# One transformer-like layer on eight cores: two more weight buffers, a first tile in five pieces, later sums, gains at the fold, a tail in halves

## The chip, the cores and the metric

The kernel runs on all 8 cores of one Trainium2 chip. Each core computes 64 of the 512 tokens of one layer to the end. The metric is the device time of the slowest core in microseconds. Names of engines: PE is TensorE, ACT is ScalarE, DVE is VectorE, POOL is GpSimd, SP is SyncE, whose queue issues the transfers.

## The reference

```python
h = x
h = h + 0.5 * swiglu_ffn(rms_norm(h, ffn1_norm), ffn1_w_gu, ffn1_w_down)      # 1024 -> 2 x 2816 -> 1024
h = h + hybrid_mixer(rms_norm(h, mix_norm), cos, sin, w_in, conv_w, ..., w_out)
h = h + memory_cross_attention(rms_norm(h, xattn_norm), rms_norm(mem, mem_norm), w_xq, w_xkv, w_xo)
h = h + 0.5 * swiglu_ffn(rms_norm(h, ffn2_norm), ffn2_w_gu, ffn2_w_down)
return rms_norm(h, final_norm)

# hybrid_mixer: half of the channels a gated causal depthwise conv of 31 taps, then layer norm and silu,
# half a differential attention of 4 heads (two softmaxes, the second times lam subtracted), then w_out
# memory_cross_attention: 4 heads of 256 over 256 memory tokens
```

All arrays are fp32; the sequence has 512 tokens, d_model is 1024.

## The kernel before

The weights are cut into 97 tiles of 128 x 2048 numbers (1 MB). A list `PLAN` gives their order: 22 `gu1` tiles of the first feed-forward with 12 `down1` between them, then two each of `conv_g`, `conv_a`, `q`, `k`, `v`, four each of `out`, `xq`, `xk`, `xv`, `xo`, then 22 `gu2` and 11 `down2`. Every engine walks through `PLAN` in this order, and each has its own program written out by hand: `use` is that of PE, `after` that of ACT and of DVE. Semaphores order them. An engine runs its instructions strictly in the order written.

Up to the keys and values all 512 tokens are computed on each core. There a matmul is made of three on split numbers: ACT rounds a weight tile to `w_hi` (`hi_part`, L471), DVE subtracts to get `w_lo` (`low_part`, L835), and PE multiplies hi by hi, lo by hi and hi by lo (L1233 to L1235). `ISSUED` says in which turn ACT and DVE do this for which tile ahead. The first two tiles come in four pieces of two chunks, each with the two chunks of x that it meets (`first_hi`, `first_lo`, `load_piece`). A chunk is 128 of the 1024 channels. Before the first piece PE runs 28 matmuls on ones (`keep_busy`).

The first norm is applied late: PE multiplies the unnormed x, ACT squares it, POOL adds the squares to `ss`, PE sums them (`token_sums`, L1284), ACT takes the root, DVE puts the inverse on a diagonal `sq` (L865), and PE spreads it over the partitions (`spread`, L1291). The second norm does the same between the tiles `conv_g` and `k`.

From `out` on a core computes its own 64 tokens only, with the raw fp32 tile as the moving operand (`own_tile`, L1261, which calls L1240). Each tile is four matmuls of 128x512. Even and odd chunks go to the two halves of the partitions; the result of a unit is copied out of PSUM (`copy_rows`, ACT for even units, L509, DVE for odd ones, L937), and PE adds and turns the halves (`fold_rows`, L1254, with L1251 and L1252). After the folds of `out` and `xo` DVE adds the residual and multiplies by the next gain (`add_own`, L939, `own_gain`, L949), and PE waits for this before `xq` and `gu2`.

In the cross attention the first score pair goes from PE to DVE (`x_maximum`), ACT (`x_exps`), DVE (`x_fold`, L985, which makes `xfold`) and back to PE (`x_turn`).

The tiles land in 9 ring slots and, as memory comes free, in 13 more buffers (`RAW_BUFFERS`; the function `allot` gives a tile the buffer that has been free longest). SP issues the transfers in the order of `PLAN`, each once the tile before it in the same buffer is used.

Of the kernel before, what the change touches and what calls it, by code (L numbers as in the profile page):

```python
# [22 lines left out]
ALU = mybir.AluOpType  # L23
# [6 lines left out]
P = 128  # L30
# [62 lines left out]

MIXED_BANK = (4, 5, 6, 7, 0, 1, 2, 3)
# [15 lines left out]
SLOTS = 9  # L110
HI_BUFS = 3
WARM_UP = 28
FIRST = 4

PIECES = 2 * FIRST - 1
# [66 lines left out]
ISSUED = [[n + 2] if n + 2 < AT["conv_g", 0] else [] for n in range(N_TILES)]  # L182

# [12 lines left out]
def hybrid_layer(nc, xT, memT, mem, positions, columns, constants, weights, out):  # L196
    base = (nc.sbuf_base + 63) // 64 * 64

    with ExitStack() as ctx:
# [17 lines left out]
        o_r = at("o_r", H + 17 * KB, [P, HEADS, OWN])  # L217
# [5 lines left out]
        v = at("v", TR, [P, TT, CONV])  # L223
        xk, mem_sqs = at("xk", TR, [P, DC, XH * OWN]), at("mem_sqs", TR, [P, MT, D])
# [10 lines left out]
        gained = at("gained", E + 4 * KB, [P, DC, OWN])  # L235
        squares = at("squares", E + 6 * KB, [P, DC, OWN])
# [24 lines left out]
        q_rows, q_raw = at("q_rows", top[0], [P, T]), at("q_raw", top[0] + 2 * KB, [P, HEADS, OWN])  # L261
        aT = more("aT", [P, HEADS, TT, OWN])
# [5 lines left out]
        pos_i = at("pos_i", top[0], [1, T], I32)  # L268
        op_b = more("op_b", [P, DC, OWN])
        u_win = more("u_win", [P, CC, CW])  # L270
        sq_parts, own_r = at("sq_parts", top[0], [P, 2, OWN]), at("own_r", top[0] + 512, [P, OWN])
        conv_y = more("conv_y", [P, CC, OWN])
        ln_r = more("ln_r", [P, OWN])
# [5 lines left out]
        raw_at += [0, 16 * KB, 24 * KB, H, H + 8 * KB, norms_at, TR + 8 * KB, ring, TR, 8 * KB]  # L279
# [26 lines left out]
        w_first = [[sem(f"w_first{n}_{p}") for p in range(FIRST - 1)] for n in range(2)]  # L306
        w_hi_act, w_lo_dve, w_used = sem("w_hi_act"), sem("w_lo_dve"), sem("w_used")
        x_landed = [sem(f"x_landed{c}") for c in range(FIRST)]
# [7 lines left out]
        chunk_squared = sem("chunk_squared")  # L316
# [17 lines left out]
        o_sq_done, o_stat, o_std, o_scaled = map(sem, ("o_sq_done", "o_stat", "o_std", "o_scaled"))  # L334
        own_added, own_gained, own_sq, own_parts, own_stat, own_std = map(sem, (
# [11 lines left out]
        y_done = sem("y_done")  # L347
# [44 lines left out]
        def first_piece(p):  # L392

            return slice(p * TILE // FIRST, (p + 1) * TILE // FIRST)

        def piece_landed(n, p):

            return w_first[n][p] if p < FIRST - 1 else w_landed[n]
# [11 lines left out]
        def _(sp):  # L410
            def load(n):
# [18 lines left out]
                elif s == SLOTS + 9:  # L430

                    sp.wait_ge(own_copied, 1)
                    sp.wait_ge(xg_lo_done, 2 * DC)
                elif s in (SLOTS + 10, SLOTS + 11):

                    sp.wait_ge(xs_done, 2)
                elif s == SLOTS + 12:

                    sp.wait_ge(mm_done, DC)
                sp.dma_start(w_raw[s][:, 0:width(n)], weights[n][:, 0:width(n)]).then_inc(w_landed[s], 16)  # L440

            def load_piece(n, p):
                cols = first_piece(p)
# [8 lines left out]
            for p in range(FIRST):  # L452
# [12 lines left out]
            sp.wait_ge(y_done, 1)  # L465
            sp.dma_start(out.rearrange("(c p) t -> p c t", p=P), y[:, :, :]).then_inc(y_stored, 16)
            sp.wait_ge(y_stored, 16)

        @block.scalar
        def _(act):  # L470
# [107 lines left out]
            def ffn2_step(step, n):  # L578

                if step % 2 == 0:  # L580
                    half = step // 2
                    if 0 <= half - 1 < UNITS_2 and half % 2 == 1:
                        copy_rows("gu2", half - 1, n - 1)
# [6 lines left out]
            def after(kind, i, n):  # L590
# [48 lines left out]
                elif kind == "v" and i == 1:  # L639
# [21 lines left out]
                    o_square(0)  # L661
                    o_square(1)
                    o_root(0)
# [18 lines left out]
                elif kind == "xk":  # L682
                    if i == 0:
                        act.wait_ge(mem_spread, 1)
                        act.activation(mem_r[:, :], bank[:, 3, 0:M], ACT.Copy).then_inc(mem_r_copied, 1)
                    copy_rows("xk", 2 * i, n)
# [3 lines left out]

# [1014 lines left out]
```

## Time and profile before

| | |
|---|---|
| Median of the 3 runs | 593.5 us |
| The runs | 592.33, 593.5, 622.65 us |
| Time of the profiled execution | 591.45 us |
| Its span, core 7 | 589.7 us |
| PE busy | 575.6 us, 98% |
| DVE, ACT, POOL busy | 269.6, 172.7, 115.3 us |
| HBM read | 105.38 MB |

The span runs from the first to the last instruction of the slowest core. The profile is of this one execution. A matmul's end is modelled in it, so matmuls overlap and a busy PE can still hold small holes. Idle times name the instruction whose semaphore came last.

### The profile page before, as it was taken

The numbers are of one execution on the slowest core, as the hardware profiler recorded it, in microseconds if no ns is written. First come the engines' busy times: TensorE is split into PE (matmuls) and PEld (weight loads), VectorE is DVE, ScalarE is ACT, GpSimd is POOL, SyncE is SP. The second block draws the span as 40 slices with busy tenths as digits, with TensorE's granted clock in tenths as the row PEclk, the third lists the DMA queues.
The fourth block names the chain that finished last, engine by engine and source line by source line (L and its number), as shares of the span: only waits on it lengthen the run. The fifth ranks groups of instructions, "written<-read, shape, count | busy, mean of one in ns | idle before, by whom it ended". The sixth has DMA issues, their size and how long they took to land.

```text
span 589.7 us, 7645 instructions; the slowest of 8 cores (587.0 to 589.7 us)
## 1 busy us (share of the span) xinstructions
PE 575.6 (98%) x3290; PEld 425.9 (72%) x3290; DVE 269.6 (46%) x348; ACT 172.7 (29%) x236; POOL 115.3 (20%) x71
## 2 busy tenths in 40 slices
PE   8999999999999999999999999999999998999995
PEld 8777888888888888888888888647867357644442
DVE  2647665454353454344444534982942433132212
ACT  3734422232222312222213311761035323122120
POOL 1599997000000000000000000527800000000000
PEclk9999999999999999999999999999999999999999
DMA  7997132231231221322211312695469999999991
GB/s 195 329 321 260 72 144 71 78 137 71 83 131 72 103 111 71 123 92 73 71 72 71 143 71 81 226 303 183 140 215 342 323 342 345 347 334 326 334 345 46
DMA packets 18596, 106.14 MB, mean 180 GB/s; under 512 B 2817, under 2 KB 3969, under 8 KB 6658
## 3 DMA queue, kind: packets, MB, share of 16 engines
q1 hardware_dynamic: 18560, 105.65, 52.5%
q8 instruction: 26, 0.43, 0.3%
q14 instruction: 8, 0.07, 0.0%
q10 hardware_dynamic: 2, 0.00, 0.0%
HBM read 105.38 MB, written 0.26 MB: 179 GB/s over the span
## 4 chain that ended last, share of the span: by engine, by line
PE 88%; DVE 6%; DMA 2%; ACT 2%; issue 1%; SPq 0%; DVEq 0%; ACTq 0%
PE bank L1233 22%; PE bank L1235 22%; PE bank L1234 22%; PE bank L1240 15%; PE bank L1251 5%; DMA hT<-in_xT 2%; DVE n_lo L854 2%; DVE w_lo L838 2%; PE bank L1252 1%; PE bank L1298 1%; PE bank L1299 1%; DVE hT L1056 1%; PE bank L1294 0%; ACT w_hi L474 0%; DVE o_r L850 0%
## 5 line engine op out<-in xcount | busy, mean ns | idle before, releaser
L1233 PE MATMUL bank<-n_hi,w_hi 128*128 128x512 f32 x384 | 151.0, 393 | 2.7 <-DVE w_lo L1196 2.0
L1235 PE MATMUL bank<-n_hi,w_lo 128*128 128x512 f32 x384 | 149.5, 389 | 0.0
L1234 PE MATMUL bank<-n_lo,w_hi 128*128 128x512 f32 x384 | 149.5, 389 | 0.0
L838 DVE TENSOR_TENSOR w_lo<-w_raw,w_hi 128x2048 fp32r<-128x2048 f32 (+1 forms) x36 | 85.8, 2387 | 34.3 <-ACT w_hi L474 34.3
L474 ACT ACTIVATE w_hi<-w_raw 128x2048 fp32r<-128x2048 f32 (+1 forms) x36 | 66.7, 1858 | 70.8 <-PE bank L1235 68.1
L1233 PEld LDWEIGHTS bank<-n_hi,w_hi 128*128 128x128 f32 x384 | 72.1, 188 | 19.8 <-issue 2.1
L1235 PEld LDWEIGHTS bank<-n_hi,w_lo 128*128 128x128 f32 x384 | 72.1, 188 | 15.2
L1234 PEld LDWEIGHTS bank<-n_lo,w_hi 128*128 128x128 f32 x384 | 72.1, 188 | 15.0 <-issue 0.2
L1233 PE MATMUL bank<-h_hi,w_hi 128*128 128x512 f32 x176 | 68.5, 389 | 0.0
L1234 PE MATMUL bank<-h_lo,w_hi 128*128 128x512 f32 x176 | 68.5, 389 | 0.0
L1235 PE MATMUL bank<-h_hi,w_lo 128*128 128x512 f32 x176 | 68.5, 389 | 0.0
L1240 PE MATMUL bank<-w_raw,op_a 128*64 128x512 f32 x240 | 55.6, 593 | 0.8 <-DVE op_a L952 0.4
L778 POOL COPY ss<-gate 128x512 f32<-128x512 f32 x1 | 0.6, 611 | 268.8 <-ACT gate L494 268.8
L1033 DVE TENSOR_TENSOR up<-bank,r_bc 128x512 f32<-128x512 f32 x22 | 15.2, 689 | 74.5 <-PE bank L1235 74.5
L1056 DVE SCALAR_TENSOR_TENSOR hT<-bank,hT 128x512 f32<-128x512 f32 x48 | 31.9, 685 | 28.6 <-PE bank L1235 28.6
L602 ACT ACTIVATE h_hi<-hf 128x512 fp32r<-128x512 f32 x22 | 13.9, 632 | 93.5 <-DVE hf L1036 93.5
L1234 PEld LDWEIGHTS bank<-h_lo,w_hi 128*128 128x128 f32 x176 | 33.0, 188 | 6.9
L1235 PEld LDWEIGHTS bank<-h_hi,w_lo 128*128 128x128 f32 x176 | 33.0, 188 | 6.9
L1233 PEld LDWEIGHTS bank<-h_hi,w_hi 128*128 128x128 f32 x176 | 33.0, 188 | 6.8
L600 ACT ACTIVATE gate<-gate 128x512 f32<-128x512 f32 x22 | 13.9, 632 | 74.5 <-DVE gate L1031 74.5
L1240 PEld LDWEIGHTS bank<-w_raw,op_a 128*64 128x64 f32 x240 | 17.9, 137 | 23.9 <-issue 23.8
L830 POOL TENSOR_TENSOR taps_x<-u_win,par 128x992 f32<-128x992 f32 x8 | 24.7, 3126 | 17.6 <-ACT u_win L633 14.8
(214 smaller groups left out, 664.8 us busy)
## 6 DMA issues: line engine op xcount, KB each, us to landing
w_raw<-in_weights SPq DMA_DIRECT2D x93, 1024.0 KB, 14.7
hT<-in_xT SPq DMA_DIRECT2D x4, 512.0 KB, 9.5
w_raw<-in_weights SPq DMA_DIRECT2D x8, 256.0 KB, 11.8
memT_raw<-in_memT SPq DMA_DIRECT2D x1, 1024.0 KB, 24.7
w_raw<-in_weights SPq DMA_DIRECT2D x2, 512.0 KB, 3.8
mem_raw<-in_mem SPq DMA_DIRECT2D x1, 1024.0 KB, 10.7
const<-in_constants SPq DMA_DIRECT2D x1, 416.5 KB, 14.3
out_yT<-y SPq DMA_DIRECT2D x1, 256.0 KB, 2.6
```

The costliest lines, as they stand in the source:

```text
L474: act.activation(w_hi[HI_SLOT[n]][:, 0:w], w_raw[RAW_SLOT[n]][:, 0:w], ACT.Copy).then_inc(w_hi_act, 1)
L600: act.activation(gate[:, i % 2, :], gate[:, i % 2, :], ACT.Silu).then_inc(silu_done, 1)
L602: act.activation(h_hi[:, i % H_SLOTS, :], hf[:, i % 2, :], ACT.Copy).then_inc(h_hi_done, 1)
L830: pool.tensor_tensor(taps_x[m % len(taps_x)][:, :, :], windows, taps, ALU.mult).then_inc(taps_done, 1)
L838: dve.tensor_tensor(w_lo[s][:, 0:w], w_raw[s][:, 0:w], w_hi[HI_SLOT[n]][:, 0:w].bitcast(F32), ALU.subtract).then_inc(w_lo_dve, 1)
L1033: dve.tensor_tensor(up[:, b, :], bank[:, gu1_banks(i)[1], :], r_bc[:, :], ALU.mult).then_inc(up_scaled, 1)
L1056: dve.scalar_tensor_tensor(out=hT[:, c, :], in0=bank[:, 4 + j, :], scalar=0.5, in1=hT[:, c, :], op0=ALU.mult, op1=ALU.add).then_inc(hT_rea ...
L1233: pe.matmul(dst, w[0], x[0], start=first, stop=False)
L1234: pe.matmul(dst, w[0], x[1], start=False, stop=False)
L1235: return pe.matmul(dst, w[1], x[0], start=False, stop=last)
L1240: return pe.matmul(dst[half, :], x, w, start=c < 2, stop=c >= count - 2)
L1251: pe.matmul(dst[0:OWN, :], w[:, 0:OWN], x, start=start, stop=stop)
```

## The change

It does the following.

- The ring has 10 slots instead of 9. Two 8 KB buffers in the memory of the residual `hT` are free from the tile `conv_a` 0 on; before, one was free from `q` 1 and one from `xk` 3. To make room, `v`, `xk` and `mem_sqs` move to other memory, as do `o_r`, `conv_y`, `ln_r`, `u_win` and `op_b`. DVE now waits for its own `q_done` before it writes `conv_y`.
- The first tile comes in five pieces of 1, 1, 2, 2 and 2 chunks, x likewise. PE runs 22 matmuls on ones instead of 28.
- Of the first norm's squares the last three are added by DVE and then once by POOL, instead of three times by POOL.
- Tile 3 is split right after tile 2, ahead of the work that follows tile 0.
- The token sums of the second norm stand in the middle of `conv_a` 1, the spread after `q` 1.
- The head sums and roots go pair by pair, and `out` 2 waits for the first pair alone until its third matmul.
- DVE makes gain times residual ahead (`own_gain_ahead`), and after a fold adds gain times the fold's result chunk by chunk (`own_gain_chunks`). PE waits chunk by chunk. The residual itself is added after that.
- The first four `gu2` tiles are in the order (0,0), (1,0), (0,1), (1,1) of unit and half.
- For the first score pair ACT loads the table of Exp before it copies the rows of `xk` 6, and DVE's maximum stands before its copy.
- The last rows are copied, folded, added and squared in halves, and y is computed and stored in halves.

The core of the diff:

```diff
+GU2 = [(0, 0), (1, 0), (0, 1), (1, 1)] + [divmod(i, 2) for i in range(4, FC)]
+LAST_FOLD = (5, 6)
...
-SLOTS = 9
+SLOTS = 10
 HI_BUFS = 3
-WARM_UP = 28
-FIRST = 4
...
+WARM_UP = 22
...
+CUTS = ((0, 1, 2, 4, 6, DC), (0, 2, 4, 6, DC))
...
-RAW_BUFFERS += [(AT["q", 1] + 0.5, N_TILES)]
-
-RAW_BUFFERS += [(AT["xk", 3] + 0.5, N_TILES)] * 2 + [(AT["xk", 3] + 0.7, N_TILES)]
+RAW_BUFFERS += [(AT["conv_a", 0] + 0.5, N_TILES)] * 2
+
+RAW_BUFFERS += [(AT["xk", 3] + 0.5, N_TILES), (AT["xk", 3] + 0.7, N_TILES)]
...
+ISSUED[0:2] = [[2, 3], []]
...
+        v = at("v", H + 16 * KB, [P, TT, CONV])
+        xk, mem_sqs = at("xk", H + 16 * KB, [P, DC, XH * OWN]), at("mem_sqs", H + 16 * KB, [P, MT, D])
...
-                elif s == SLOTS + 9:
+                elif s in (SLOTS + 9, SLOTS + 10):
...
-            for p in range(FIRST):
-
-                sp.dma_start(hT[:, 2 * p:2 * p + 2, :], x_view[:, 2 * p:2 * p + 2, :]).then_inc(x_landed[p], 16)
+            for p in range(len(CUTS[0]) - 1):
+
+                c0, c1 = CUTS[0][p:p + 2]
+                sp.dma_start(hT[:, c0:c1, :], x_view[:, c0:c1, :]).then_inc(x_landed[p], 16)
...
+                if phase == 0 and chunk >= DC - 3:
+                    if chunk == DC - 1:
+
+                        pool.wait_ge(late_squares, 2)
+                        pool.wait_ge(ss_done, DC - 3)
+                        pool.tensor_tensor(ss[:, :], ss[:, :], square_of(0, DC - 2), ALU.add).then_inc(ss_done, 3)
+                    return
...
-                if phase < 2:
-                    own_gain(phase, b)
+                else:
+                    dve.wait_ge(own_added, 2)
+                dve.tensor_tensor((op_b, op_a)[phase][:, :, :], h_own[:, :, :], gain((G_XATTN, G_FFN2)[phase], 0, DC),
+                                  ALU.mult).then_inc(gained_ahead, 1)
...
+                dve.wait_ge(folded, UNIT[unit] + 1)
+                dve.wait_ge(gained_ahead, phase + 1)
+                for k in range(4):
+                    c = 4 * b + k
+                    dve.scalar_tensor_tensor(out=dst[:, c, :], in0=folded_out(unit)[:, k, :],
+                                             scalar=par[:, g + c:g + c + 1], in1=dst[:, c, :], op0=ALU.mult,
+                                             op1=ALU.add).then_inc(own_gained, 1)
...
+                        own_gain_chunks(0, 0)
+                        copy_rows("out", 1, n)
                         add_own(0, 0, 1.0)
-                        copy_rows("out", 1, n)
...
+                    if gained_before is not None:
+                        pe.wait_ge(own_gained, gained_before + c + 1)
...
-                    last_tokens(n, i, 2)
-                    if i:
+                    last_tokens(n, i, 2, (lambda: token_sums(1, 3)) if i else None)
+                elif kind == "k":
+                    if i == 0:
                         pe.wait_ge(const_landed, 16)
                         pe.wait_ge(col_std, 2)
                         spread(1, 3)
-                elif kind == "k":
...
                     elif i == 2:
-                        pe.wait_ge(o_scaled, 2)
+                        pe.wait_ge(o_scaled, 1)
...
+                        for b in range(2):
+                            dve.tensor_tensor(y[:, 4 * b:4 * b + 4, :], gained[:, 4 * b:4 * b + 4, :], each(own_r[:, :], 4),
+                                              ALU.mult).then_inc(y_done, 1)
```

How instructions move, at three places. First ACT, at the end of the `xk` tiles: `rows` is the copy for the fold, `xk` the folded query, `xp` the first exponent of a pair. Before:

```order
L509 ACTIVATE rows<-bank 128x512
L551 ACTIVATE xk<-bank 128x4x64
L509 ACTIVATE rows<-bank 128x512
L480 ACT_TABLE_LOAD
L480 ACTIVATE small<-small 128x1
L555 ACTIVATE xp,small<-bank,small 128x256
L551 ACTIVATE xk<-bank 128x4x64 x2
```

After the change:

```order
L562 ACTIVATE xk<-bank 128x4x64
L491 ACT_TABLE_LOAD
L491 ACTIVATE small<-small 128x1
L520 ACTIVATE rows<-bank 128x512
L562 ACTIVATE xk<-bank 128x4x64
L566 ACTIVATE xp,small<-bank,small 128x256
L562 ACTIVATE xk<-bank 128x4x64
```

The table load and the small activation that triggers it stand ahead of the copy of `rows`, and one `xk` copy stands ahead of the first `xp`.

Second DVE, from the fold of `out` to the second half's norm: `op_b` is the operand of `xq`, `h_own` the residual. Before:

```order
L944 SCALAR_TENSOR_TENSOR h_own<-bank,h_own 128x256
L952 TENSOR_TENSOR op_b<-h_own,par 128x256
L937 COPY rows<-bank 128x512
L944 SCALAR_TENSOR_TENSOR h_own<-bank,h_own 128x256
L952 TENSOR_TENSOR op_b<-h_own,par 128x256
L960 TENSOR_REDUCE sq_parts<-squares 128x64 x2
```

After the change:

```order
L978 TENSOR_TENSOR op_b<-h_own,par 128x512
L988 SCALAR_TENSOR_TENSOR op_b<-bank,par,op_b 128x64 x4
L964 COPY rows<-bank 128x512
L969 SCALAR_TENSOR_TENSOR h_own<-bank,h_own 128x256
L988 SCALAR_TENSOR_TENSOR op_b<-bank,par,op_b 128x64 x4
L969 SCALAR_TENSOR_TENSOR h_own<-bank,h_own 128x256
L1003 TENSOR_REDUCE sq_parts<-squares 128x64 x2
```

A gain of all 512 columns stands ahead of the fold, four small operations right behind it, and the addition to the residual behind the copy of `rows`.

Third PE, from `conv_g` 1 to the first key matmul: `n_own` is the operand of `conv_g`, `conv_a` and `q`, `ss` the squares, `sq` the diagonal. Before:

```order
L1275 MATMUL bank<-w_raw_111,n_own 128x512 x4
L1288 MATMUL bank<-ones,ss 128x1 x4
L1275 MATMUL bank<-w_raw_112,n_own 128x512 x4
L1294 MATMUL bank<-sq,ones 128x512
L1240 MATMUL bank<-w_raw_113,n_own 64x512 x4
L1233 MATMUL bank<-n_hi,w_hi_142 128x512
```

After the change:

```order
L1348 MATMUL bank<-w_raw_117,n_own 128x512 x4
L1348 MATMUL bank<-w_raw_118,n_own 128x512 x2
L1361 MATMUL bank<-ones,ss 128x1 x4
L1348 MATMUL bank<-w_raw_118,n_own 128x512 x2
L1309 MATMUL bank<-w_raw_119,n_own 64x512 x4
L1367 MATMUL bank<-sq,ones 128x512
L1302 MATMUL bank<-n_hi,w_hi_144 128x512
```

The four sums over `ss` stand inside `conv_a` 1, and the matmul on `sq` behind `q` 1, ahead of the keys.

## Rows read from the trace of the kernel before

**Rows 1.** The cores view: each core's span and mean granted TensorE clock.

```profile
core 5: 589.6 us, clock 0.994
...
core 7: 589.7 us, clock 0.998
```

**Rows 2.** The waits of PE on core 7: total us, times, longest.

```profile
PE bank L1233 <- DVE w_lo L1196: 2.0, 2, 1.3
PE bank L1251 <- DVE xfold L988: 1.2, 1, 1.2
...
PE bank L1233 <- DVE w_lo L838: 0.7, 1, 0.7
PE bank L1294 <- DVE sq L865: 0.7, 1, 0.7
PE bank L1240 <- DVE op_a L952: 0.4, 2, 0.2
```

**Rows 3.** Stretches of core 7: length, busy by engine, clock, DMA share, GB/s.

```profile
400.00:433.00 33.00, 33.00 (x183) 26.91 (x182) 19.61 (x27) 2.79 (x3) 24.73 (x8) 1.00 0.44 154
433.00:570.00 137.00, 133.91 (x1282) 75.31 (x1283) 40.94 (x105) 41.26 (x88) 0.00 (x0) 1.00 0.99 330
577.00:578.00 1.00, 1.00 (x8) 0.29 (x4) 0.00 (x0) 0.00 (x0) 0.00 (x0) 1.00 0.06 25
```

**Rows 4.** Timeline of core 7 at the start: start, us, instruction, idle and releaser.

```profile
1.02 9.46 PE L1353 MATMUL bank<-ones 128*128 128x128 f32 x56 [1.02 <-POOL small L755]
...
15.30 1.34 ACT L484 ACTIVATE n_hi<-hT,par 128x512 fp32r<-128x512 f32 x2 [2.27 <-DMA hT<-in_xT]
...
18.22 0.47 PE L1233 MATMUL bank<-n_hi,w_hi 128*128 128x512 f32 x1 [1.33 <-DVE w_lo L1196]
```

**Rows 5.** The same stretches view for core 5, at its start.

```profile
9.00:11.00 2.00, 0.51 (x5) 0.32 (x3) 0.68 (x2) 0.63 (x1) 0.00 (x0) 1.00 1.01 322
11.00:13.00 2.00, 1.36 (x4) 1.16 (x5) 0.77 (x2) 1.03 (x2) 0.00 (x0) 0.75 1.04 401
13.00:15.00 2.00, 2.00 (x6) 1.52 (x6) 2.00 (x4) 1.85 (x4) 0.00 (x0) 0.50 1.06 398
```

**Rows 6.** Timeline of core 7 where tile 3 begins.

```profile
45.49 1.90 ACT L474 ACTIVATE w_hi<-w_raw 128x2048 fp32r<-128x2048 f32 x1
...
48.76 0.39 PE L1235 MATMUL bank<-n_hi,w_lo 128*128 128x512 f32 x1
...
49.88 0.50 PE L1233 MATMUL bank<-n_hi,w_hi 128*128 128x512 f32 x1 [0.73 <-DVE w_lo L838]
```

**Rows 7.** Timeline of PE on core 7, out and the first xq tile.

```profile
459.63 1.03 PE L1240 MATMUL bank<-w_raw,op_a 128*64 128x512 f32 x4
461.04 2.79 PE L1240 MATMUL bank<-w_raw,op_a 128*64 128x512 f32 x12 [0.39 <-DVE op_a L927]
...
464.18 1.03 PE L1240 MATMUL bank<-w_raw,op_a 128*64 128x512 f32 x4
465.43 1.08 PE L1240 MATMUL bank<-w_raw,op_b 128*64 128x512 f32 x4 [0.22 <-DVE op_b L952]
```

**Rows 8.** Timeline of DVE on core 7: 64 columns, and the fold's addition.

```profile
437.48 0.25 DVE L906 TENSOR_SCALAR fold<-const,small 128x64 f32<-128x64 f32 x1
...
464.40 0.42 DVE L944 SCALAR_TENSOR_TENSOR h_own<-bank,h_own 128x256 f32<-128x256 f32 x1 [3.50 <-PE bank L1252]
```

**Rows 9.** The chain that ended last, at the cross attention: start, us, what.

```profile
488.00 1.28 ACT L480
...
490.53 0.32 PE bank L1251
```

**Rows 10.** Timeline of core 7 at the end, ACT, DVE and SyncE.

```profile
581.77 0.60 ACT L509 ACTIVATE rows<-bank 128x512 f32<-128x512 f32 x1 [6.85 <-PE bank L1240]
...
585.95 0.69 DVE L1191 TENSOR_TENSOR y<-gained,own_r 128x512 f32<-128x512 f32 x1
586.67 0.40 SPq L466 DMA_DIRECT2D out_yT<-y  x1
```

More of the change, by code:

```diff
@@ L582, in ffn2_step @@
                     if 0 <= half - 1 < UNITS_2 and half % 2 == 1:
[L583 removed]
+                        copy_rows("gu2", half - 1, n - 1 if half > 1 else n)
                     if 0 <= half - 3 < UNITS_2:
@@ L685, in after @@
                         act.activation(mem_r[:, :], bank[:, 3, 0:M], ACT.Copy).then_inc(mem_r_copied, 1)
+                    if i == 3:
+                        load_table(ACT.Exp)
                     copy_rows("xk", 2 * i, n)
@@ L689, in after @@
                     if i == 3:
-                        load_table(ACT.Exp)
+                        xk_copy(2)
                         x_exps(0)
-                        xk_copy(2)
                         xk_copy(3)
@@ L722, in after @@
                     elif i == FC // 2 - 1:
-                        copy_rows("down2", 1, n)
-                        own_square(2, 1)
+                        act.wait_ge(w_used, n + 1)
+                        act.wait_ge(folded, UNIT["down2", 1] - 1)
+                        for t in range(2):
+                            cols = slice(2 * t * P, 2 * (t + 1) * P)
+                            act.activation(rows[:, 1, cols], bank[:, rows_bank(("down2", 1)), cols],
+                                           ACT.Copy).then_inc(last_rows, 1)
+                        for t in range(2):
+                            act.wait_ge(own_added, 6 + t)
+                            act.activation(squares[:, 4 + 2 * t:6 + 2 * t, :], h_own[:, 4 + 2 * t:6 + 2 * t, :],
+                                           ACT.Square).then_inc(own_sq, 1)
                         own_root(2)
             def first_hi(n, p):
-                cols = first_piece(p)
+                cols = first_piece(n, p)
                 act.wait_ge(piece_landed(n, p), 16)
@@ L951, in own_gain @@
                 dve.wait_ge(own_added, 2 * phase + b + 1)
-                dve.tensor_tensor((op_b, op_a, gained)[phase][:, c0:c0 + 4, :], h_own[:, c0:c0 + 4, :],
-                                  gain((G_XATTN, G_FFN2, G_FINAL)[phase], c0, 4), ALU.mult).then_inc(own_gained, 1)
+                dve.tensor_tensor(gained[:, c0:c0 + 4, :], h_own[:, c0:c0 + 4, :], gain(G_FINAL, c0, 4),
+                                  ALU.mult).then_inc(own_gained, 1)
             def own_reduce(phase, b):
@@ L1199, in _ @@
             dve.wait_ge(par_landed, 16)
-            for p in range(FIRST):
-                for c in (2 * p, 2 * p + 1):
+            for p in range(len(CUTS[0]) - 1):
+                for c in chunks_of(0, p):
                     gained_lo(c, G_FFN1, c + 1)
@@ L1259, in fold_rows, with own_tile @@
                 last.then_inc(folded, 1)
-            def own_tile(n, unit, half, x, between=None):
+            def own_tile(n, unit, half, x, between=None, gained_before=None):
                 for k in range(4):
```

157 lines of the change are left out of this document (94 added, 63 removed).

## The prediction

> **What bounds the kernel now.** I read the list of cores first, then core 7, which ends last: its waits, its busy time in stretches, its timeline at the places where TensorE (PE) waited, and the chain that ended last. Cores 5 and 7 end last, at 589.6 and 589.7 us [rows 1]. The list of waits says that PE waited only a handful of times, and never for a weight transfer directly: at the start for the low part of the first tile (2.0 us), then for `w_lo` of tile 3, for the norm diagonal `sq`, for `xfold`, and twice for `op_a` [rows 2]. The kernel is therefore a PE stream with small holes. The second bound is close behind it. From 433 to 570 us the DMA engines are 0.99 busy at 330 GB/s, and they go quiet between 577 and 578 us [rows 3]. A weight tile of 1 MB takes 1.049 MB / 330 GB/s = 3.2 us there. PE finishes its last tile just before ScalarE (ACT) starts at 581.77 [rows 10]; with four matmuls of 0.43 us it began that tile at about 580.0. The last tile landed some 2 us earlier. So the holes cannot all be closed unless the transfers end earlier too.
>
> How I measure a hole: a 128x512 fp32 matmul leaves two records, and six of them fill 2.79 us, the last counted at its full 0.6, so starts follow each other by (2.79 - 0.6)/5 = 0.44 [rows 7]. The idle time that a row prints is smaller than the hole, as ends are modelled. I take start to start, less the usual step.
>
> **The sum, in the order of the program.**
>
> Start: 0. The first piece of tile 0 becomes one chunk, warm-up goes from 28 to 22 matmuls. The 56 warm-up records take 9.46 us, so 22 matmuls take 7.4 and PE is free 2.0 us sooner [rows 4]. If the first chunk is there, PE starts up to 2.0 us sooner. But on core 7 PE then stood until 18.22 for chunks 4 and 5, whose input x landed at 15.30 [rows 4]. That piece is cut and queued as before, behind the same bytes. On such a core an earlier start only makes the hole wider. Since the slowest core counts, I take 0, with 2.0 less and 1.0 more (two more issues ahead of that piece) as bounds.
>
> Late squares on DVE: two 128x512 additions, about 0.7 us each (the nearest row, y, is that size [rows 10]), in place of two on POOL. They stand behind the pieces of tile 1, where DVE has nothing to do on core 7. PE did not wait for the sums there: 0. If that cover were gone they would cost 1.4.
>
> Tile 3 (`ISSUED`): its rounding to `w_hi` stood behind the first SiLU chain, at 45.49, and PE started it at 49.88 after a start at 48.76; matmuls on split weights leave one record each, so their step is half of 0.44: 1.12 - 0.22 = 0.90 [rows 6]. Now it stands ahead of that chain, over 10 us sooner. Saved 0.9 (on a core that waits less, less; bound 0.3). On DVE its subtraction now stands ahead of the norm diagonal, which PE wants only with the third chunk of tile 2; for that I take 0.
>
> Spread after q: PE waited 0.7 by the row for `sq` [rows 2], about 0.16 more from start to start, as in [rows 6, 7]. The spread now stands behind the four matmuls of q, 1.9 us, which cover it. The tables that it feeds are wanted by the keys only after half of tile k. Saved 0.9.
>
> Heads: PE began out 2 at 461.04 after starts at 459.63 and 460.07 [rows 7]: 461.04 - 460.50 = 0.54. Sums and root of the first pair now come about 0.9 us sooner, and only it is wanted. Saved 0.55.
>
> Scaling at the fold: before, PE waited for an addition and a gain of 128x256, 0.42 each [rows 8], and restarted at 465.43 instead of 464.18 + 0.87 = 465.05 [rows 7]: 0.38. Now the gained residual is made ahead, in DVE idle time, and only one 128x64 operation stands before the first matmul. A row of 64 columns took 0.25 [rows 8], so four take at most 1.0 against 0.84 before. Behind them waits the copy of `rows`, which PE wants two matmuls later; I take 0.1 back: 0.28. The same for xo, 0.28. For the second xo half the order of the gu2 tiles puts a whole tile between, so its hole (0.41; the row's idle is about 0.2 of the 0.4 [rows 2]) goes fully. Together 1.0. The bounds are 0 (the four small operations just replace the wait) and 1.2.
> Trainium skill, VectorE: DVE Perf Modes, section on the TRN2 errata: each operation pays a fixed cost, so many small tiles pay it many times. By its formula four operations of 64 columns take 4 x (120 + 64)/0.96 GHz = 0.77 us (an estimate) against 0.39 for one of 256. The rows give the same kind of price, 0.25 against 0.42; by the page the gain would be nearer 1.1 than 1.0.
>
> Cross attention: the Exp table load, 1.28 at 488.00, stood between the rows copy and the first exponent, and PE took `xfold` up at 490.53 [rows 9]. It now runs while ACT is idle before the copy. In its place comes one `xk` copy of about 0.35, so PE restarts about 0.95 sooner. Saved 0.95; bounds 0 and 1.2, the whole wait [rows 2].
>
> Tail: rows in halves lets the fold begin 0.2 sooner, half the addition and half the squares stand on the path; y in halves costs 0.15 more arithmetic and one more issue of 0.4 [rows 10], but half of the store starts sooner. I take 0.4, bounds 0 and 0.7.
>
> Sum: 0.9 + 0.9 + 0.55 + 1.0 + 0.95 + 0.4 = 4.7 on core 7. Core 5 ends with it [rows 1] but need not have all of the 0.9 of tile 3; I take 4.5 for the slowest core.
>
> Buffers: they shorten nothing by themselves, since PE waits for no late transfer. They pay for the 4.5. From 400 to 433 us the DMA engines are busy only 0.44 [rows 3], 18 us free. A tenth ring slot and the second half of the residual's memory, both free before that stretch, let two more tiles come in that stretch, so the full queue ends 2 x 3.2 = 6.4 us sooner. The margin of 2 us becomes 2 + 6.4 - 4 = over 4. The queue of SyncE then issues `mem` behind two tiles more, which are themselves that much earlier.
>
> In time: the profiled execution has a span of 589.7 and a time of 591.45; the median shown is 593.5, 2.05 above, the lowest 592.33, 0.9 above. 591.45 - 4.5 = 586.95; with the middle of the two offsets, 1.5, **588.4**.
>
> **Rivals.**
> A, the forecast: 588.4.
> B, the start helps the slowest core too: 588.4 - 2.0 = 586.4. For it: every core whose pieces come in time has the 2.0. Against: the hole that ended at 18.22 was bound by x.
> C, the transfers do not end earlier (the two buffers fill in the full stretch instead of the free one). Then PE may gain only the margin of 2, and 0.4 in the tail: 591.45 + 1.5 - 2.4 = 590.6. Against: both are free by then, and 18 us of transfer are unused.
> D, the change does next to nothing: each hole is filled by the next late thing (copy of rows, DVE's small operations), half of the 4.3 that I expect between tile 3 and gu2: 590.5; all of it: 592.7.
> E, slower. With six warm-up matmuls fewer, PE idles longer before the first pieces and its clock falls. On core 5 PE was busy 0.51 of 2 us from 9 to 11, and from 13 to 15 the granted clock was 0.50, the level of 1.2 GHz [rows 5]; with the 0.75 of the 2 us before, that is 3 us at half clock, a price of 1.5. It decides from three such drops on, while PE has work (4.5 against 4.5); with five it is 588.4 + 7.5 = 595.9. Against: no other low clock stands in the page before the end, and the drop on core 5 fell where PE had to wait for data anyhow.
> Trainium skill, TensorE: Matmul & The Clock Gate, Part 1: the half clock is the default, and an array that idles falls back to it. By that rule E happens on more cores than before, but costs only what its rows cost.
>
> **How the numbers follow.** A 0.62, B 0.12, C and D together 0.20, E 0.06, with 0.02 of it beyond 2% of the time before. The range takes in B with some of the tail and heads (585.8) and C and D up to nearly no gain (592.2); 8 in 10. Two per cent, 11.9 us, is about what a measurement of this kernel can tell from no change. No case of mine is that far below 593.5; so faster 0.01, within 2% 0.97, slower 0.02.
>
> **What would show it.** In the waits of PE the rows `w_lo` L838 and `sq` are gone, `xfold` is below 0.4, `op_a` and `op_b` near 0. The DMA engines go quiet at about 570 us while PE ends its last tile at about 577. The prediction is wrong if waits for copies of `rows` stand where `op_a` stood, if DMA is still busy at 575, or if the half clock shows behind 20 us.

## The result and the profile after

The change made the kernel a little faster. In some executions of every kernel two cores or more were granted a lower TensorE clock for a while, so times are compared over executions without such cores, and spans and stretches over cores whose mean granted clock stayed above 0.985, called undisturbed; the plain medians, 594.23 and 592.91, mix both. The three undisturbed executions took 585.37, 587.72 and 587.84 us after, and the four before took 591.6 to 593.5 us. The means are 587.0 and 592.4, 5.4 us apart; the ratio is 0.990 with a 95% interval of 0.987 to 0.993, so within 2%. The forecast was 588.4.

The list of cores, for the execution profiled after (585.37 us), answers to [rows 1]. It ended 6.1 us sooner, and the cores lie close together:

```profile
core 3: 583.6 us, clock 1.000
core 7: 583.5 us, clock 0.999
```

The waits of PE on core 3, in full, answer to [rows 2] (L1302 is the old L1233; the columns are the same):

```profile
PE bank L1302 <- DVE w_lo L1260: 3.1, 3, 1.7
PE bank L1425 <- POOL small L775: 1.0, 1, 1.0
PE bank L1320 <- ACT rows L739: 0.5, 1, 0.5
PE bank L1320 <- ACT rows L520: 0.4, 1, 0.4
PE bank L1320 <- DVE v L949: 0.3, 1, 0.3
PE bank L1320 <- ACT squares L743: 0.3, 1, 0.3
```

`sq`, `xfold`, `op_a` and the `w_lo` of tile 3 are gone. The wait at the start has grown, from 2.0 to 3.1 us. `rows` L739 and `squares` lie in the tail; `rows` L520 is the copy ahead of the last query fold in the cross attention. None of these three is new. In the kernel before they stand in two rows, the first of which holds the same 0.4 at the cross attention and 0.7 in the tail:

```profile
PE bank L1251 <- ACT rows L509: 1.1, 2, 0.7
PE bank L1251 <- ACT squares L537: 1.1, 1, 1.1
```

So PE's waits in the tail fell from 1.8 to 0.8 us. Core 0, not the slowest, shows one more wait, which was not there before. It is for the diagonal of the first norm; the 0.7 of [rows 2] was for the second one's:

```profile
PE bank L1367 <- DVE sq L892: 0.5, 1, 0.5
```

Stretches of core 3, about where [rows 3] has its own:

```profile
395.00:429.00 34.00, 34.00 (x176) 27.64 (x175) 20.66 (x28) 2.79 (x3) 24.74 (x8) 1.00 0.64 211
429.00:564.00 135.00, 134.14 (x1298) 73.25 (x1298) 43.90 (x119) 40.63 (x87) 0.00 (x0) 1.00 0.97 324
564.00:570.00 6.00, 6.00 (x44) 2.20 (x42) 1.13 (x3) 1.14 (x3) 0.00 (x0) 1.00 0.72 268
570.00:572.00 2.00, 2.00 (x12) 0.70 (x10) 0.93 (x2) 0.00 (x0) 0.00 (x0) 1.00 0.04 8
```

The free stretch took in more (share 0.64 where it was 0.44), and the queue is quiet from 570 us on, while PE is full until 576.8. The timeline of PE on core 3 between the last tile of `out` and the first of `xq`, then DVE's at the same place, answering to [rows 7, 8]:

```profile
461.23 1.03 PE L1309 MATMUL bank<-w_raw,op_a 128*64 128x512 f32 x4
462.09 1.03 PE L1309 MATMUL bank<-w_raw,op_b 128*64 128x512 f32 x4
```

```profile
461.45 0.86 DVE L988 SCALAR_TENSOR_TENSOR op_b<-bank,par,op_b 128x64 f32<-128x64 f32 x4 [3.17 <-PE bank L1321]
462.31 0.69 DVE L964 COPY rows<-bank 128x512 f32<-128x512 f32 x1
```

The `xq` tile starts 0.86 us behind the last two matmuls of `out`, which is two plain steps and no hole. The four chunk additions take 0.86 together. Core 3 at the cross attention, for [rows 9]:

```profile
484.20 0.60 ACT L520 ACTIVATE rows<-bank 128x512 f32<-128x512 f32 x1 [3.72 <-PE bank L1321]
...
484.96 0.48 ACT L566 ACTIVATE xp<-bank,small 128x256 f32<-128x256 f32 x1
...
486.14 0.32 PE L1320 MATMUL bank<-xfold,xp 128*64 128x128 f32 x1
```

The first exponent starts 0.76 us behind the start of the copy, with no table load between. And the end, for [rows 10]:

```profile
576.81 0.66 ACT L739 ACTIVATE rows<-bank 128x256 f32<-128x256 f32 x2 [6.85 <-PE bank L1309]
...
577.74 0.57 DVE L1244 SCALAR_TENSOR_TENSOR h_own<-bank,h_own 128x128 f32<-128x128 f32 x2 [6.81 <-PE bank L1321]
...
578.07 0.58 ACT L743 ACTIVATE squares<-h_own 128x128 f32<-128x128 f32 x2 [0.60 <-DVE h_own L1244]
...
579.21 0.31 ACT L552 ACTIVATE own_r<-bank,small 128x64 f32<-128x64 f32 x1 [0.55 <-PE bank L1321]
...
580.14 0.76 DVE L1254 TENSOR_TENSOR y<-gained,own_r 128x256 f32<-128x256 f32 x2
580.59 0.95 SPq L477 DMA_DIRECT2D out_yT<-y  x2
```

To find where the time went I cut each core's trace at the end of PE's last matmul on a tile. On undisturbed cores most of these stretches agree to 0.02 us between cores, executions and kernels, unless an edit touches them, so they resolve far more than the time of a whole run. The exceptions are the start, T2 (below), T3 and the tail of the kernel before (11.38 to 11.97 and 7.92 to 8.32 us by core), and T48 to T51, which took up to 0.6 us more on one or two cores in three experiments. `T` counts tiles from 0:

| Stretch, us | before, core 7 | after, core 3 | difference |
|---|---|---|---|
| start to end of T1 | 37.35 | 37.00 | -0.35 |
| T2 | 11.80 | 11.80 (core 0: 12.53) | 0 |
| T3 | 11.91 | 10.88 | -1.03 |
| T4 to T33 | 315.52 | 315.52 | 0 |
| T34 to T41 (conv, q, k 0, k 1) | 44.70 | 43.74 | -0.96 |
| T45 to T47 (out 1 to 3) | 6.27 | 5.68 | -0.59 |
| T48 to T51 (xq) | 8.52 | 8.28 | -0.24 |
| T56 to T59 (cross attention, xv) | 26.40 | 25.30 | -1.10 |
| T64 (first gu2) | 2.62 | 2.34 | -0.28 |
| T65 to T68 | 7.53 | 7.12 | -0.41 |
| end of T96 to end | 7.93 | 6.83 | -1.10 |
| all others | 109.1 | 109.1 | 0 |

The rows from T2 on give 5.7 us, and the start of these two cores the rest of the 6.1. On core 5, the second slowest before, T3 took 11.38, so that there the change took only 0.5 from it; the mean over the eight cores is 0.9.

### The profile page after: what moved, and what is told of

Read it like the earlier page. It is cut to its first block, busy times and chain, and to the rows that moved or that the text cites. A ratio compares the mean times of both kernels' runs of the same rounds, so it can differ in the third digit from the quotient of the medians.

```text
span 583.6 us, 7651 instructions; the slowest of 8 cores (582.3 to 583.6 us)
## 1 busy us (share of the span) xinstructions
PE 573.3 (98%) x3278; PEld 421.4 (72%) x3278; DVE 277.5 (48%) x367; ACT 173.4 (30%) x239; POOL 110.3 (19%) x69
## 4 chain that ended last, share of the span: by engine, by line
PE 96%; DMA 2%; DVE 1%; ACT 0%; SPq 0%; issue 0%; DVEq 0%; ACTq 0%
PE bank L1302 23%; PE bank L1304 23%; PE bank L1303 23%; PE bank L1309 16%; PE bank L1320 6%; PE bank L1348 2%; DMA hT<-in_xT 2%; PE bank L1321 1%; PE bank L1371 1%; PE bank L1372 1%; PE bank L1367 0%; PE bank L1361 0%; DVE n_lo L881 0%; PE bank L1474 0%; SPq L452 0%
## 5 line engine op out<-in xcount | busy, mean ns | idle before, releaser
L1302 PE MATMUL bank<-n_hi,w_hi 128*128 128x512 f32 x384 | 151.1, 394 | 3.1 <-DVE w_lo L1260 3.1
L865 DVE TENSOR_TENSOR w_lo<-w_raw,w_hi 128x2048 fp32r<-128x2048 f32 (+1 forms) x36 | 81.6, 2272 | 31.4 <-ACT w_hi L485 31.4
L1302 PEld LDWEIGHTS bank<-n_hi,w_hi 128*128 128x128 f32 x384 | 72.1, 188 | 19.5 <-DVE n_lo L881 3.0
L1302 PE MATMUL bank<-h_hi,w_hi 128*128 128x512 f32 x176 | 68.5, 389 | 0.0
L1302 PEld LDWEIGHTS bank<-h_hi,w_hi 128*128 128x128 f32 x176 | 33.0, 188 | 6.9
L1309 PEld LDWEIGHTS bank<-w_raw,op_a 128*64 128x64 f32 x240 | 16.0, 137 | 24.0 <-issue 23.6
L1320 PEld LDWEIGHTS bank<-const,rows 128*64 128x64 f32 x232 | 16.8, 138 | 15.5 <-issue 8.1
```

What stands on the lines that cost most here:

```text
L865: dve.tensor_tensor(w_lo[s][:, 0:w], w_raw[s][:, 0:w], w_hi[HI_SLOT[n]][:, 0:w].bitcast(F32), ALU.subtract).then_inc(w_lo_dve, 1)
L1302: pe.matmul(dst, w[0], x[0], start=first, stop=False)
L1309: return pe.matmul(dst[half, :], x, w, start=c < 2, stop=c >= count - 2)
L1320: pe.matmul(dst[0:OWN, :], w[:, 0:OWN], x, start=start, stop=stop)
```

## The experiments

Each one is the changed kernel with one part undone, except `e1_buffers_alone`. What an edit does to its stretch was read on the undisturbed cores of the profiled execution.

**The buffers without the rest.** The kernel before, with the memory map and the ring of the change:

```diff
-SLOTS = 9
+SLOTS = 10
-RAW_BUFFERS += [(AT["q", 1] + 0.5, N_TILES)]
-RAW_BUFFERS += [(AT["xk", 3] + 0.5, N_TILES)] * 2 + [(AT["xk", 3] + 0.7, N_TILES)]
+RAW_BUFFERS += [(AT["conv_a", 0] + 0.5, N_TILES)] * 2
+RAW_BUFFERS += [(AT["xk", 3] + 0.5, N_TILES), (AT["xk", 3] + 0.7, N_TILES)]
```

> The kernel before with the buffers and the memory moves of the change alone. Theory 1 (the buffers shorten nothing, TensorE never waited for a transfer): time within 0.2% of before, span of an undisturbed core 587 to 590 us, the waits of TensorE as in the kernel before; only the queue ends sooner: the DMA engines go quiet at about 571 to 573 us instead of 577 to 578. Rival (in timed runs the transfers were already late and the profiled execution hid it): 1 to 2 us faster than before.

PE's stretches from T4 on are those of the kernel before, and so is the tail, 7.93 (8.51 on one core). Spans of 22 undisturbed cores average 589.3 us, as do 30 of the kernel before on the same chip (589.3). But the transfers end early. Core 1:

```profile
433.00:570.00 137.00, 133.91 (x1284) 75.20 (x1284) 40.65 (x104) 40.51 (x87) 0.00 (x0) 1.00 0.99 329
570.00:575.00 5.00, 5.00 (x38) 1.93 (x36) 2.06 (x4) 0.42 (x1) 0.00 (x0) 1.00 0.02 8
```

In the kernel before the same five microseconds were 0.98 busy on core 7. The last tile landed at 574.3 to 578.3 us by core before, and here at 570.4 to 573.8. Between the landing of a tile and PE's last use of the tile before it, the smallest distance grew from 1.7 to 3.4 us (by core) to 7.1 to 8.9: some 5.5 us of margin, and no time.

**The rest without the buffers.**

```diff
-SLOTS = 10
+SLOTS = 9
-RAW_BUFFERS += [(AT["conv_a", 0] + 0.5, N_TILES)] * 2
+RAW_BUFFERS += [(AT["q", 1] + 0.5, N_TILES)]
```

> The changed kernel with the 9 ring slots and the buffers of before. Theory 1 (the buffers pay for the rest): TensorE reaches the last down2 tiles some 4 us sooner than before, while the queue, full from the value tiles on, ends about 2.4 us sooner, at 575 to 576 us; so the last tiles are waited for, 0.5 to 1.5 us, and the time is 0.7 to 1.5 us above the changed kernel. Rival (the queue moves along with TensorE and the old margin of 2 us is enough): no wait for a transfer, time as the changed kernel within 0.3 us.

All stretches are those of after up to T92, then the last tiles wait: T95 and T96 take 4.41 to 5.63 us where they took 3.43, and on core 1 T93 and T94 half a microsecond more. PE on core 0, where a row says for the first time that PE waits for a transfer:

```profile
566.73 4.46 PE L1309 MATMUL bank<-w_raw,hid 128*64 128x512 f32 x20
572.41 1.94 PE L1309 MATMUL bank<-w_raw,hid 128*64 128x512 f32 x8 [1.22 <-DMA w_raw<-in_weights]
574.88 1.94 PE L1309 MATMUL bank<-w_raw,hid 128*64 128x512 f32 x8 [0.54 <-DMA w_raw<-in_weights]
```

That is 1.0 to 2.2 us of the 5.7, more than the 0.5 to 1.5 expected. So the closed holes need the buffers, but only for that part: 3.5 to 4.7 us of gain come without them. Spans say the same: 32 undisturbed cores average 585.0 us, 4.3 below the kernel before. With all of the change the smallest margin was 2.7 to 5.4 us by core in the execution profiled after and 5.7 to 7.4 when the kernel was run again, so the closed holes use up 1.5 to 4 of the 8 that the buffers had brought; without the buffers, as much from the 1.7 to 3.4 of before leaves about what PE waits here.

**Table load and maximum behind the copy of rows, as before.**

```diff
-                    if i == 3:
-                        load_table(ACT.Exp)
-                        xk_copy(2)
...
+                        load_table(ACT.Exp)
+                        xk_copy(2)
...
-                    if i == 3:
-                        x_maximum(0)
...
+                        x_maximum(0)
```

> The changed kernel with the Exp table load, the first maximum and the xk copy in the order of before. Theory 1 (the table load was the hole): TensorE waits again 1.2 us for xfold, and the stretch from the last xk tile to the last xv tile is 26.4 us instead of 25.3; everything else as in the changed kernel, so the span is 1.1 us longer at equal start. Rival (the exponent waits for the maximum, not for the table): under 0.4 us longer.

T56 to T59 takes 26.40 us again, +1.10. The wait for `xfold` is back, 1.2 us; core 3:

```profile
484.51 0.60 ACT L520 ACTIVATE rows<-bank 128x512 f32<-128x512 f32 x1 [5.23 <-PE bank L1319]
485.13 1.28 ACT L491 ACT_TABLE_LOAD   x1
486.12 0.15 DVE L1025 TENSOR_SCALAR small<-small 128x1 f32<-128x1 f32 x1
486.53 0.46 ACT L566 ACTIVATE xp<-bank,small 128x256 f32<-128x256 f32 x1
487.65 0.32 PE L1318 MATMUL bank<-xfold,xp 128*64 128x128 f32 x1 [1.23 <-DVE xfold L1030]
```

PE's turn begins 3.14 us behind the start of the copy; with the change it is 1.94 (484.20 to 486.14). The edit undoes two moves at once, and the rows tell that the gain needs both. The exponent also waits for the negated maximum, which DVE (L1025) has ready at 486.27. With the table loaded early and the maximum still late it could start at 486.27 instead of 486.53, 0.3 us sooner and not 1.1; with the maximum alone moved it would still stand behind the table. With the change the maximum was ready at 484.35. No run moves one without the other.

**The gain behind the fold again, with the new order of gu2**, and **the old order of gu2 with the gain ahead.**

```diff
-                        own_gain_chunks(0, 0)
+                        gain_after(0, 0)
...
```

> The changed kernel with addition and then gain of four chunks after each fold, as before; the new order of the gu2 tiles stays. Theory 1: the holes of 0.38 us are back ahead of xq 0 and gu2 0, none ahead of gu2 2 because a whole tile stands between: 0.6 to 0.9 us longer in the two stretches together. Rival (the small operations cost what they save, since the copy of rows stands behind them): 0 to 0.2 us.

```diff
-GU2 = [(0, 0), (1, 0), (0, 1), (1, 1)] + [divmod(i, 2) for i in range(4, FC)]
+GU2 = [divmod(i, 2) for i in range(FC)]
```

> The changed kernel with the gu2 tiles in the order of before, both halves of unit 0 first; the gains at the fold stay. In the changed kernel the stretch from gu2 0 to gu2 4 takes 7.12 us, before it took 7.53. Theory 1 (the order hides the second fold of xo): 0.3 to 0.45 us come back in this stretch. Rival (the gains at the fold alone do it): 7.1 to 7.2 us.

The first diff shows one fold of four; the others are edited alike. With the gain behind the fold, xq takes 8.59 us (+0.31) and the first gu2 tile 2.69 (+0.35), while T65 to T68 stays at 7.10. With the old order, nothing changes: 2.34 and 7.12. This was missed: I had put the 0.41 us of the second `xo` half down to the order of the tiles. Either edit alone removes that hole, and the kernel would not need both.

**Tile 3 split where it was before.**

```diff
-ISSUED[0:2] = [[2, 3], []]
```

> The changed kernel with tile 3 split where it was before, behind the work that follows tile 0. Theory 1: TensorE waits again for w_lo of tile 3, by 0.9 us from start to start, so tile 3 takes 11.8 to 12.0 us instead of 10.9. Rival (the later diagonal in the changed kernel costs part of it): the stretch of tile 2 is then 0.3 to 0.5 us shorter than in the changed kernel on cores where TensorE waited for sq.

T3 takes 11.25 to 12.20 us instead of 10.88. But T2 takes 11.80 on all eight cores. In kernels with the move one or two undisturbed cores of most executions, mostly such as end T1 early (34.2 to 36.5 us), need 11.86 to 12.53 for T2; in the kernel before, the earliest core (34.66) took 11.80. (One core with the buffers alone took 12.52 too, but for another reason: from 35 to 39 us its granted clock was 0.57.) DVE on core 0, after the change:

```profile
33.80 2.69 DVE L865 TENSOR_TENSOR w_lo<-w_raw,w_hi 128x2048 fp32r<-128x2048 f32 x1
...
36.42 0.17 DVE L888 RECIPROCAL small<-small 128x4 f32<-128x4 f32 x1
36.62 0.89 DVE L892 TENSOR_TENSOR sq<-const,small 128x512 f32<-128x512 f32 x1
```

and DVE on core 0 in this experiment:

```profile
33.80 0.18 DVE L887 RECIPROCAL small<-small 128x4 f32<-128x4 f32 x1 [0.61 <-ACT small L510]
34.01 0.89 DVE L891 TENSOR_TENSOR sq<-const,small 128x512 f32<-128x512 f32 x1
```

The subtraction of tile 3 delays the diagonal by its own 2.7 us. It costs up to 0.7 us on an early core. On the undisturbed core that ended T1 last, which counts, it cost nothing in all executions but one: with 10 matmuls on ones core 5 ended T1 last, at 37.67, and took 12.08.

**y and its store in one piece.**

```diff
-                        for b in range(2):
-                            dve.tensor_tensor(y[:, 4 * b:4 * b + 4, :], gained[:, 4 * b:4 * b + 4, :], each(own_r[:, :], 4),
-                                              ALU.mult).then_inc(y_done, 1)
+                        dve.tensor_tensor(y[:, :, :], gained[:, :, :], each(own_r[:, :], DC), ALU.mult).then_inc(y_done, 1)
```

> The changed kernel with y computed and stored in one piece; rows, fold, addition and squares stay in halves. The tail from ScalarE's first copy of the last rows to the end took 7.9 us before and 6.8 after. Theory 1 (the gain of the tail is in the halves ahead of the root, y in halves is about even): 6.7 to 6.9 us. Rival (the first half of the store hides the second, worth about 0.3): 7.0 to 7.2 us. If the halves of y were worth all of it: 7.8.

The tail takes 7.10 us, +0.27. Core 1:

```profile
579.86 0.69 DVE L1252 TENSOR_TENSOR y<-gained,own_r 128x512 f32<-128x512 f32 x1
580.58 0.40 SPq L476 DMA_DIRECT2D out_yT<-y  x1
```

The store is issued 0.72 us behind the start of y, against 0.45 with halves. The second store's issue lies under the first one's transfer. That leaves 0.83 of the tail to the halves of rows, sum and squares, by difference: no run undoes them.

**The start.** Five runs: 28 or 10 matmuls on ones instead of 22, four pieces instead of five, x issued from ACT's queue instead of SP's, and the changed kernel once more.

```diff
-WARM_UP = 22
+WARM_UP = 28
```

> The changed kernel with 28 matmuls on ones. Theory 1 (the start is bound by the arrival of x and weights on the slowest core): tile 1 ends at 36 to 38 us on the slowest core as with 22, time within 0.5 us of the changed kernel, first real matmul at 10.2 us or later. Rival B (the earlier start reaches the slowest core): 1 to 2 us slower than the changed kernel. Rival E (the idle clock costs with 22): faster than the changed kernel by 1 us or more, and less half clock in the records of the first 20 us.

```diff
-WARM_UP = 22
+WARM_UP = 10
```

> The changed kernel with 10 matmuls on ones instead of 22, so TensorE stands idle for about 3 to 5 us ahead of the first piece. Rival E of the prediction (idle TensorE loses its clock, and that costs): on most cores the granted clock is 0.5 for some us between 5 and 20 us, and tile 1 ends 0.5 to 1.5 us later on the cores whose data came in time; time 0.3 to 1.5 us above the changed kernel. Theory 1 (the start is bound by arrival anyway): low clock is seen but tile 1 ends as before on the slowest core, time within 0.3 us.

```diff
-CUTS = ((0, 1, 2, 4, 6, DC), (0, 2, 4, 6, DC))
+CUTS = ((0, 2, 4, 6, DC), (0, 2, 4, 6, DC))
```

> The changed kernel with tile 0 in four pieces of two chunks as before. Theory 1: the piece with chunks 4 and 5 sets the end of tile 1 either way: slowest core's tile 1 ends at 36 to 38 us, time within 0.5 us of the changed kernel. Rival B: one chunk first gives TensorE work while the rest arrives, so four pieces are 0.7 to 1.5 us slower. A third: two transfers fewer bring chunks 4 and 5 sooner, and four pieces are up to 1 us faster.

```diff
-                sp.dma_start(hT[:, c0:c1, :], x_view[:, c0:c1, :]).then_inc(x_landed[p], 16)
...
+                act.dma_start(hT[:, c0:c1, :], x_view[:, c0:c1, :]).then_inc(x_landed[p], 16)
```

> The changed kernel with the five pieces of x issued by ScalarE's queue while SyncE issues the weights, so that x and weights are issued side by side. Theory 1 (the start is bound by what the memory brings to eight cores at once): the pieces land no sooner, tile 1 ends as in the changed kernel, time within 0.7 us of it. Rival (SyncE's issues, 0.4 to 1.0 us each, hold the pieces back): chunks 4 and 5 land 1 to 3 us sooner and the time is 1 to 2 us shorter, a better kernel than both.

> The changed kernel itself, once more, beside the next two: how much its start alone varies. In the kernels with the start of the change the slowest core ended tile 1 at 37.0, 38.2 and 40.4 us in single executions. Expected: time 586 to 589 us, 1.0% below before; every stretch behind tile 3 as in the first profile to 0.1 us; the slowest core's tile 1 ends anywhere from 36.5 to 40 us.

Here nothing is exact. In one execution the end of T1 varies by 1.4 to 5 us over the undisturbed cores, and between executions the latest one came anywhere from 37.0 to 40.4 us, whatever the kernel. Of the changed kernel run again all six executions took 607.6 us or more, so that the 586 to 589 expected can be held against spans alone. In the changed kernel a core's span is its end of T1 plus 546.6 us, a bit more where T2 waits. So I took the mean span over all undisturbed cores of all executions, against that of the kernel before measured beside it on the same chip:

| Kernel | cores, executions | mean span, us | kernel before | difference |
|---|---|---|---|---|
| changed, again | 22, 6 | 582.3 | 588.5 | -6.2 |
| 10 matmuls on ones | 12, 3 | 582.9 | 588.5 | -5.6 |
| x from ACT's queue | 20, 4 | 584.1 | 588.5 | -4.4 |
| 28 matmuls on ones | 38, 6 | 583.5 | 589.3 | -5.9 |
| four pieces | 28, 4 | 583.5 | 589.3 | -5.8 |

The means of single executions of one kernel scatter by about 0.6 either way, with 10 matmuls by up to 1.4. Within that, neither the number of matmuls nor the fifth piece changes anything. The whole change's -6.2 against the 5.7 of the fixed stretches leaves at most about half a microsecond for the start, not told from none. x from ACT's queue is the exception: 1.8 us worse than the changed kernel beside it, with no execution's mean below 583.7 against none above 582.7, and neither of the two outcomes expected. The rows of ACT on core 7, of the changed kernel run again and then of this one, show its wait for the last two chunks of x:

```profile
16.12 1.34 ACT L495 ACTIVATE n_hi<-hT,par 128x512 fp32r<-128x512 f32 x2 [0.16 <-DMA hT<-in_xT]
```

```profile
19.41 1.33 ACT L492 ACTIVATE n_hi<-hT,par 128x512 fp32r<-128x512 f32 x2 [3.95 <-DMA hT<-in_xT]
```

Core 7 is the worst. Over the eight cores the last piece of x landed at 17.3 us on average instead of 15.7, and the one before it at 14.2 instead of 13.4, while the first two pieces of tile 1 landed earlier, at 15.4 and 17.2 instead of 16.6 and 18.7. So with two queues weights that were wanted later came ahead of x that was wanted sooner. That this is all of the 1.8 us is not shown.

Does an idle PE lose its clock here? Granted clock from 5 to 20 us (the last number but two) of the changed kernel's core 3, then of core 2 with 28 matmuls, core 2 with four pieces, and core 5 with 10 matmuls:

```profile
5.00:20.00 15.00, 11.86 (x61) 9.70 (x60) 9.11 (x15) 9.53 (x17) 1.65 (x2) 1.00 1.03 284
```

```profile
5.00:20.00 15.00, 12.09 (x63) 9.91 (x62) 8.35 (x14) 8.15 (x16) 0.48 (x1) 0.89 1.00 287
```

```profile
5.00:20.00 15.00, 10.80 (x48) 8.98 (x47) 8.40 (x13) 8.71 (x15) 1.04 (x1) 0.77 1.03 284
```

```profile
5.00:20.00 15.00, 10.93 (x33) 8.39 (x34) 8.40 (x13) 7.93 (x13) 1.04 (x1) 0.77 1.00 246
```

The granted clock was below full in this window with 28 matmuls on 3 of 8 cores, with four pieces on 5 of 8, with 10 matmuls on 5 of 8, and with the change as it is on none in one execution and 3 of 8 in the other; the three runs with y in one piece, with the gain behind the fold and with tile 3 split late, whose first 20 us are the same program, had it on 1, 4 and 6 of 8. 0.89 is 11% of 15 us, at most 1.65 us lost; 0.77 is at most 3.5. With 10 matmuls the mechanism of rival E does show: on core 5 PE did nothing from 5 to 7 us, and then

```profile
7.00:9.00 2.00, 1.78 (x5) 1.48 (x6) 1.16 (x3) 0.66 (x2) 0.00 (x0) 0.64 1.18 175
```

On the other cores the fall came later, most often after PE had stood for input between pieces, which no warm-up of these covers. Core 2 with 28 matmuls, which ended T1 last of its execution, at 39.47:

```profile
14.00:16.00 2.00, 0.00 (x0) 0.00 (x1) 1.97 (x4) 1.81 (x4) 0.00 (x0) 1.00 1.05 401
16.00:18.00 2.00, 1.97 (x5) 1.62 (x6) 1.98 (x4) 1.82 (x4) 0.00 (x0) 0.54 1.06 394
18.00:20.00 2.00, 2.00 (x7) 1.53 (x7) 2.00 (x4) 2.00 (x5) 0.00 (x0) 0.61 1.18 320
```

PE did nothing for two microseconds and then worked through the half clock, which took (0.46 + 0.39) x 2 = 1.7 us from it. This matters more than the means tell. In the 14 profiled executions there are 92 undisturbed cores. On 56 of them the clock stayed full until T1 ended, at 36.1 us on average. On the other 36 it fell before that, and T1 ended at 37.9. In 13 of the 14, before the change as behind it, the undisturbed core that ended T1 last was one of the 36; the only exception is the execution profiled after. The 1.8 us between the two averages are about the price of one fall. How much of them is the clock and how much the late input that comes ahead of it is not separated.

The fall doesn't follow the idle time alone: the changed kernel's core 3 kept 1.00 with almost nothing to do from 13 to 15 us:

```profile
13.00:15.00 2.00, 0.42 (x2) 0.00 (x0) 1.99 (x3) 1.75 (x4) 0.00 (x0) 1.00 1.05 407
```

Trainium skill, TensorE: Matmul & The Clock Gate, Part 1: an array that idles falls back to the half clock. Core 2 with 28 matmuls agrees with it, 0.54 after two microseconds without work; core 3 of the changed kernel, 0.42 busy of 2 us, shows no fall.

## Why the prediction was right, and where it was off

The forecast, case A, gave 588.4 us, and undisturbed executions took about 587.0 (mean of the three). Its mechanism holds in the main: a PE stream with small holes, closed one by one, and buffers that pay for it. Several terms were mis-sized or put down to the wrong edit. Step by step:

- **Start, 0.** The cause named holds: PE is free sooner and the wait for `w_lo` grows from 2.0 to 3.1 us. Core 3 then stood for chunks 2 and 3, whose x landed late, as core 7 did for 4 and 5 [rows 4]:

```profile
12.22 1.34 ACT L495 ACTIVATE n_hi<-hT,par 128x512 fp32r<-128x512 f32 x2 [1.38 <-DMA hT<-in_xT]
...
15.14 0.47 PE L1302 MATMUL bank<-n_hi,w_hi 128*128 128x512 f32 x1 [1.72 <-DVE w_lo L1260]
```

  The size is settled only to about half a microsecond.
- **Late squares, 0.** No PE wait follows on the slowest core. They cost more DVE time than the 1.4 taken: on core 3 the first addition took 1.78 us and the second 0.69, 2.5 together.
- **Tile 3, 0.9:** 1.03 measured on the cores compared, 0.9 in the mean. But the step "on DVE its subtraction now stands ahead of the norm diagonal; for that I take 0" failed on early cores: there T2 takes up to 0.7 us more, as PE waits for `sq`. The times of the changed kernel don't show it, as in its traces such a core was never the last.
- **Spread after q, 0.9:** 0.96. **Heads, 0.55:** 0.59. No run isolates either, but the stretches hold no other edit that PE waited for.
- **Gains and order of gu2, 1.0:** 0.93 (0.24, 0.28, 0.41). The sum is right, one attribution is wrong: the 0.41 does not hang on the order of the tiles. The 0.1 taken for the copy of `rows` behind the small operations was not seen as a wait. Trainium skill, VectorE: DVE Perf Modes, section on the TRN2 errata: a fixed cost per operation, by which I had an estimate of 0.77 us for four of 64 columns, 0.19 each. The trace agrees: the four fill 0.86, and as each is 0.28 long, their starts follow each other by (0.86 - 0.28)/3 = 0.19.
- **Cross attention, 0.95:** 1.10, between the bounds. The term names the table load alone. The run that undoes it shows that the maximum, at its old place, would have left only about 0.3 of the gain; the sum came out because the change moves both. PE still waits 0.26 start to start, since `xfold` needs the exponent, its inverse and one product after the copy; before, that was 1.45.
- **Tail, 0.4:** 1.10. This was the term mis-sized most, and lies outside its own bounds of 0 to 0.7. By the rows at the end and [rows 10], the sum of `h_own` comes 0.46 us sooner after the start of the copy (0.93 against 1.39), squares another 0.13, `own_r` 0.25, the store's issue 0.27. The fold starts on the first half of rows while the second is copied, and so on: the halving acts at four handovers, and the 0.4 did not credit them all. The list of waits behind the prediction had shown what there was to gain, 1.8 us for `rows` and `squares` in the tail, but the prediction names neither wait. I had also charged y in halves with 0.15 and an issue; it gains 0.27.
- **Buffers:** they shorten nothing alone, as the first run shows. The margin came out at 5.1 us on core 3, "over 4" being forecast, but at 2.7 on core 5; the queue went quiet at 570. Their price if absent is 1.0 to 2.2 us, so rival C's gain of 2.4 would have been too small: PE gets 3.5 us or more without them, because at most about 4 of the 5.7 come out of the margin.
- **From the sum to the time.** Undisturbed executions of before average 592.4, 1.0 above the profiled 591.45; I had taken 1.5. With that and 5.7 in place of 4.5 the sum is 586.7, against 587.0 measured. So of the 1.4 us between forecast and result 1.2 is the sum, mostly the tail, 0.5 the offset, and 0.3 goes the other way.

The rivals: B (586.4) is nearer to the 587.0 than the forecast is, but not by its mechanism, since 28 matmuls give the same spans as 22 to within the scatter. C falls by the quiet queue at 570. D falls by the list of waits, in which no wait has taken the place of a closed one: `rows` L520, 0.4, was there before. E falls by 10 matmuls on ones: still 5.6 us faster than before. The fall of the clock exists, but with 28 matmuls too. Its price was read rightly, 1.5 against 1.7; the argument against it, that on core 5 it fell where PE had to wait anyhow, does not fit its own row, in which PE was busy 2.00 of 2 us at 0.50 [rows 5]. The sign named for being wrong, a half clock behind 20 us, is absent from the execution profiled after, but four undisturbed cores of the experiments had it, one of them with 0.56 from 20 to 22 us.

## What to carry to other kernels

Cut the trace of the bounding engine at fixed points of its program and compare the pieces: here most of them repeat to 0.02 us, while whole runs scatter by 2 us, so edits of 0.3 us could be told apart. When holes are closed on the compute engine, ask how far the transfers are ahead; two early buffers bought 5.5 us of margin, of which the closed holes used 1.5 to 4. In a tail of short dependent steps on several engines, the starts of the rows moved up at each of four handovers, so count every one. Where two edits aim at the same wait, undo each alone: of the gain ahead and the order of gu2 one was enough, and the table load and the maximum are worth little apart.

## What had not been expected of the hardware

- The end of the second tile varies by up to 5 us between the cores of one execution. When the pieces of x land and whether the granted clock falls for a while both go with it. Behind it the changed kernel's stretches are nearly fixed, so this decides the time; it is now the largest term left, several times any single hole.
- Spreading the first transfers over two queues made the last pieces of x later, not earlier (17.3 us instead of 15.7), with +1.8 us in the mean span.
- A 128x512 addition on DVE took 1.78 us at 25.24 on core 3 and 1.75 at 27.82 on core 0, each while POOL was adding too; the ones behind them took 0.69.
